# The point in a hybrid backbone's start at which SyncE asks for two tiles of x

## What was changed

SyncE's wait ahead of the loads of x tiles 1 and 0 names an earlier modulation product: `p_mod.at(5)` is raised by the last matmul of weight tile 5 (the sixth), `p_mod.at(7)` by that of tile 7 (the eighth). Nothing else is changed; the same bytes are moved.

```diff
@@ sync_program
             if t == 3:
                 sp.dma_start(out=flat(xh), in_=xh_d).then_inc(*x_in["h"].up("x", 16))

-        sp.wait_ge(*p_mod.at(7))
+        sp.wait_ge(*p_mod.at(5))
         for t in (1, 0):
             sp.dma_start(out=flat(xt[t]), in_=xs_d[t]).then_inc(*x_in[t].up("x", 16))
```

## The program it belongs to

```python
mod_lat = (jax.nn.silu(c) @ w_ada[l] + b_ada[l])[:, None, :]
sh1, sc1, g1, sh2, sc2, g2 = jnp.split(mod, N_MOD, axis=-1)
h = rms_norm(x, p["norm1"]) * (1 + sc1) + sh1
o, hf, hb = mixer(h, h0_fwd, h0_bwd, p)      # z = h @ p["w_in"]; RG-LRU and spatial gating
x = x + g1 * o
h = rms_norm(x, p["norm2"]) * (1 + sc2) + sh2
x = x + g2 * conv_ffn(h, p, grid)
```

## Baseline

| what | value |
|---|---|
| median of 3 runs | 722.97 us (722.09 to 723.06) |
| the profiled execution's own time | 723.1 us |
| its span, slowest core (of 716.5 to 721.3 us) | 721.3 us |
| TensorE matmul busy | 612.4 us (85%) |
| VectorE, ScalarE busy | 470.8 us (65%), 408.8 us (57%) |
| mean busy share of the DMA engines, first 72 us, in slices of 18 us | about 0.8, 0.9, 0.9, 0.7 of full |
| chain of waits, 26.0 to 48.9 us | transfer of a `win` tile |
| chain of waits, 49.1 to 62.6 us | mostly the input projection on TensorE |

### Its profile

One profiled execution on the slowest core, in us unless ns is written; L12 is line 12 of the kernel. 1 busy time (PEld: TensorE's weight loads), 2 busy tenths in 40 slices (PEclk: granted clock), 3 DMA queues, 4 the chain that ended last, 5 costly groups with the idle time before them and its releaser, 6 DMA issues.

```text
span 721.3 us, 9537 instructions; the slowest of 8 cores (716.5 to 721.3 us)
## 1 busy us (share of the span) xinstructions
PE 612.4 (85%) x3100; PEld 276.9 (38%) x3100; DVE 470.8 (65%) x547; ACT 408.8 (57%) x507; POOL 149.5 (21%) x181
## 2 busy tenths in 40 slices
PE   0456786968669889899977999999999999999993
PEld 0122242436324334344433444446444444444441
DVE  1255989799894569778979889820243356789213
ACT  1447689978843688655794645641123477766311
POOL 2001000110100001303233200311011028875202
PEclk9997897989569999999999999999999999999997
DMA  8997812694991534953333454999439575999922
GB/s 181 229 212 186 134 26 43 106 153 72 222 283 38 92 58 79 156 88 59 61 57 58 69 93 104 193 160 157 75 59 140 95 117 88 213 206 163 170 38 116
DMA packets 23334, 87.45 MB, mean 121 GB/s; under 512 B 2805, under 2 KB 3061, under 8 KB 22264
## 3 DMA queue, kind: packets, MB, share of 16 engines
q0 software_dynamic: 18720, 63.58, 54.7%
q1 hardware_dynamic: 4568, 23.27, 9.9%
HBM read 144.11 MB, written 6.30 MB: 209 GB/s over the span
## 4 chain that ended last, share of the span: by engine, by line
PE 53%; DVE 17%; ACT 12%; issue 9%; DMA 7%; DVEq 1%; SPq 0%; POOL 0%; ACTq 0%; POOLq 0%
PE psum_all L744 14%; PE psum_all L793 11%; PE psum_all L889 5%; DMA sb_wring<-win 4%; DVE ft_p L1654 3%; PE psum_all L509 3%; PE psum_all L875 3%; PE psum_all L677 3%; PE psum_all L731 2%; DMA x<-xs 2%; PE psum_all L558 2%; DVE ft_p L1657 2%; PE psum_all L852 2%; DVE ft L1593 2%; PE psum_all L543 2%
## 5 line engine op out<-in xcount | busy, mean ns | idle before, releaser
L744 PE MATMUL psum_all<-h,sb_wring 128*128 128x512 bf16 x768 | 173.4, 383 | 10.5 <-DVE ft L1596 6.4
L744 PEld LDWEIGHTS psum_all<-h,sb_wring 128*128 128x128 bf16 x768 | 74.8, 98 | 105.0 <-issue 20.5
L1204 ACT ACTIVATE ft<-psum_all,sb_pp 128x1024 f32<-128x1024 f32 x48 | 57.3, 1198 | 46.3 <-PE psum_all L744 46.3
L1593 DVE SCALAR_TENSOR_TENSOR ft<-psum_all,sb_pp,ft 128x1008 f32<-128x1008 f32 x48 | 60.6, 1262 | 24.4 <-ACT ft L1204 24.2
L1596 DVE SCALAR_TENSOR_TENSOR ft<-psum_all,sb_pp,ft 128x1008 f32<-128x1008 f32 x48 | 60.8, 1268 | 5.0
L793 PE MATMUL psum_all<-hid,sb_wring 128*128 128x512 bf16 x264 | 60.1, 385 | 0.9 <-DVE hid L1583 0.9
L1654 DVE SCALAR_TENSOR_TENSOR ft_p<-psum_all,sb_pp,ft_p 128x510 f32<-128x510 f32 x48 | 35.7, 744 | 16.5 <-ACT ft_p L1265 16.5
L358 POOL DMA_DIRECT2D sb_wring<-wup x36 | 20.0, 557 | 118.7 <-PE psum_all L677 51.2
L875 PE MATMUL psum_all<-h_p,sb_wring 128*128 128x512 bf16 x192 | 42.6, 379 | 1.4 <-DVE ft_p L1657 1.4
L875 PE MATMUL psum_all<-h_p,wring 128*128 128x512 bf16 x192 | 42.2, 379 | 1.2 <-DVE ft_p L1657 1.2
L1606 DVE SCALAR_TENSOR_TENSOR xres<-psum_all,sb_modT,xres 128x1024 f32<-128x1024 f32 x8 | 10.3, 1281 | 48.0 <-PE psum_all L793 48.0
(11 more groups left out here) (195 smaller groups left out, 1056.9 us busy)
## 6 DMA issues: line engine op xcount, KB each, us to landing
sb_wring<-wup POOLq DMA_DIRECT2D x36, 512.0 KB, 7.1
sb_wring<-wada POOLq DMA_DIRECT2D x24, 512.0 KB, 13.3
x<-xs SPq DMA_DIRECT2D x4, 2048.0 KB, 17.4
sb_wring<-wdn POOLq DMA_DIRECT2D x20, 384.0 KB, 12.6
sb_wring<-win POOLq DMA_DIRECT2D x13, 512.0 KB, 9.5
wring<-wup POOLq DMA_DIRECT2D x12, 512.0 KB, 10.0
wring<-wdn POOLq DMA_DIRECT2D x12, 384.0 KB, 14.1
xres<-xs SPq DMA_DIRECT2D x4, 1024.0 KB, 17.2
```

What stands on the lines that cost most here:

```text
L744: ins = pe.matmul(ps[:, b + t, :], lhsT=wcol(s, k, h), rhs=h2[:, k, cols(t)], start=k == 0, stop=k == 7)
L1204: act.activation(out=ft[:, o, h, :], in_=wide(b), func=AF.Identity, bias=pp[:, pcols("fb", fc)], scale=pp[:, pcols("fw", 48 + fc)]).then_i ...
L1593: dve.scalar_tensor_tensor(out=sv[:, :, 1:64], in0=pv[:, :, 0:63], scalar=pp[:, pcols("fw", fc)], in1=sv[:, :, 1:64], op0=ALU.mult, op1=AL ...
```

## On the chip

New time over old: 1.0124, so slower.

| | before | after |
|---|---|---|
| median | 722.33 us (10 runs) | 731.91 us (8 runs) |
| ratio, 95% interval | | 1.0124 (1.0105 to 1.0142) |
| span of the slowest core, profiled execution | 721.3 us | 730.4 us |
| mean of the eight cores' spans | 718.8 us | 727.6 us |
| first projection starts, mean of eight cores | 48.8 us | 58.0 us |

The kernel became slower by about 9.0 us (0.0124 x 722.33; 7.6 to 10.3 by the interval). The ratio leaves out executions with a disturbed clock, which the plain medians hold.

A forecast was written before the change was run, and what follows sets the result against it. The prediction took the DMA engines to bound the kernel where the change acts, with a weight transfer on the path. It summed 723.0 + 5.3 (delay) - 0.3 (ScalarE's wait) = 728.0 us, range 723.2 to 730.0.

The forecast's parts named there:

- A weight transfer stands on the path, x does not: Before the first projection: TensorE waits for the first win tile until 49.10 us; an earlier x removes next to nothing.
- The request moves by 6.4 us: SyncE's issue of x tiles 1 and 0: from 46.49 us to the sixth product's end at 40.1, 6.4 us earlier.
- x takes half of the engines, so a weight tile takes 6.6 us: Weight loads beside x: 6.6 us a tile instead of 3.2 alone, read from two tiles taking 13.1 us.
- The delay of the win tile: First win tile's landing: some 6.5 us of weight transfer stretch to 13, so near 55 us instead of 48.9.
- x begins to flow 2 us after its request: Start of x's transfer after SyncE's issue: about 2 us, an estimate.
- Two small gains: Projection up to 1 us shorter with operands complete at its start; ScalarE's wait for x tile 1 gone, 0.3 us.
- The modulation is delayed less than the win tile: Modulation ahead of the first projection: about 3 us later, against 6 us for the win tile.
- No later slack takes it back: After the win tile: both projections, the sums and all that follows move by about 5 us, with no later slack seen.
- the sum of 5 us: Whole kernel: 5.3 us of delay less 0.3 us of ScalarE's wait, from 723.0 to 728.0 us.
- The rival that the queued weight packets go ahead of x: At the DMA queues: win tile lands on time, end stays at 723.0 us; within 0.2% was given 0.12.

## Review

### Why the prediction was right in direction and too small

**The main cause.** Asked for after the sixth weight tile instead of the eighth, the two tiles of x flow while the last of the modulation's weight tiles and the first of the input projection (the win tile) are still on their way. By the packet counts (123 and 122 in 8 us) the DMA engines then take one packet of weights and one of x in turn. A weight packet lands 4 KB, one of x 16 KB; beside x the weights landed 0.055 MB a us instead of 0.164 alone. The win tile, for which TensorE waits, came about 9 us later (the first projection started at 58.0 us instead of 48.8 in the mean of the cores), and the end moved by as much: ratio 1.0124, about 9.0 us. With the same early request and the same bytes, but x cut into packets of 4 KB, the kernel was only 2.5 us slower than before (ratio 1.0035, 0.7 to 4.3 us), and the cut alone, with the late request, made no difference (0.9998). So it is the size of x's packets in the turn that makes most of the cost.

The Trainium skill, "DMA: Bandwidth & Descriptors", section "Queues, rings and completion order", says that each DMA engine goes round-robin between its queue rows at the granularity of packets. The trace agrees: 123 packets of weights and 122 of x in 8 us, and 126 and 122 in 5 us with the small packets. Set beside the sizes of the two transfers' rows, that rule pointed to less than half for the weights.

**Point by point.**

- *A weight transfer stands on the path, x does not.* Right. Before the change ScalarE waited 1.29 us for tile 1 of x, but TensorE's sums of its squares stood behind the input projection of tiles 3 and 2. After it, ScalarE squared tile 1 at 65.96 us without a wait, and nothing was won.
- *The request moves by 6.4 us.* Right: 46.49 to 39.74 us on the slowest cores, 6.75 us, and 6.6 us in the mean of the eight.
- *x takes half of the engines, so a weight tile takes 6.6 us.* This is the step that failed. The 6.6 us were the mean of two weight tiles at the kernel's start, which together took 13.1 us while x was in flight. The two were not alike. By their loads' times from issue to landing (core 7), the tiles landed at 19.8 us (2.3 + 17.5), 24.2 us (2.8 + 21.4) and 32.9 us (3.3 + 29.6): one took 4.4 us and the next 8.7. From 19 to 21 us x's queue held only a small load of 64-byte packets, and the weights landed 0.32 MB in 2 us, 0.16 MB a us; from 23 to 30 us, beside 16 KB packets of x, they landed 0.37 MB in 7 us, 0.053 MB a us. The average over both hid a rate that is a third of the undisturbed one, not half, and after the change the win tile too took 8.7 us (core 4, from the tile before it). As a share of the engines' time the half was not far off: the weights had about 40% beside x. But each of their packets also took longer there, 0.48 us against 0.40 alone (after the change, mean of the cores), and so what they landed fell to a third. The delay of the win tile was forecast as 6 us and was about 9.
- *x begins to flow 2 us after its request.* Mis-sized the other way, and no row of the kernel before gave the 2 us: in the packet records the first packet of x ended 4.5 us after the request in the mean of the cores (39.6 to 44.1 us). With the measured rates in the mean of the cores, 41 weight packets a us alone and 13 beside x, the sum comes out: the 4.7 us of transfer that were left at 44.1 us (48.8 - 44.1) stretch to 4.7 x 41 / 13 = 14.8, so the projection would start at 58.9; it started at 58.0.
- *Two small gains.* Neither came. The projection was to run up to 1 us shorter, with its operands complete at its start: on core 4 it took 6.30 us before and 6.57 us after. In both kernels its matmuls there followed each other every 0.43 us, but for the last few, so the operands had not held it back before. The 0.3 us of ScalarE's wait was not on the path.
- *The modulation is delayed less than the win tile.* Right. The eighth modulation tile landed 2.5 us later in the mean of the cores (45.4 to 48.0 us), the win tile 9.2 us. On the slowest core after the change VectorE had modulated tiles 3 and 2 by 54.7 us, and TensorE still idled until 57.23 us for the win tile.
- *No later slack takes it back.* Right. With the request after the seventh tile the first projection started 2.1 us later and the cores' spans grew by 2.5; with only one of the two tiles of x asked for early 5.9 and 5.4; with the change itself 9.2 and 8.8.

So the path and the direction were right, and the sum of 5 us for a cost of 9 came in the main from one rate read over too long a stretch; x, whose first packets came some 2 us later than assumed (44.1 instead of 42.1 us), hid part of that error. The rival that the queued weight packets go ahead of x did not occur: they shared the engines from x's first packet on.

### What to carry to other kernels

Before two transfers are allowed to overlap, ask which of them somebody waits for, and read the rate of that one from a stretch in which both queues are full throughout, not from an interval between two landings. The share of a queue can be set by the size of its packets: where a transfer that isn't urgent must start early, narrower rows for it leave more of the engines to the urgent one (here +2.5 us instead of +9.0). Better still, hold it back until the urgent one has landed, as this kernel did before.

### What the runs showed of the hardware

- Two queues on the same DMA engines advanced packet by packet: in four stretches with work on both the counts were 94 and 95, 123 and 122 (x in packets of 16 KB), 126 and 122 (4 KB), 85 and 82 (64 bytes).
- By the packet records, in the mean of the cores, a 16 KB packet of x took 0.73 us (after the change, 46 to 54 us) and a 4 KB one 0.20 us (x in 4 KB packets asked for after the sixth weight tile, 44 to 48 us); the weight packets beside them took 0.48 and 0.36 us, alone 0.40 us.
- The first packet of x ended 4.5 us after its request when three weight tiles and the gates' weights were still to land (after the change), and 3.0 us after it when only the win tile's rest and the gates' weights were (before), in the mean of the cores.
- Splitting a 2 MB load into four of 4 KB a partition did not slow it where it ran late, much of the time alone: asked for after the eighth weight tile, tile 0's last packet ended at 63.6 us in the mean of the cores, against 64.2 us whole.
